# A hybrid transformer layer on eight cores: the order of every engine's instructions from another model of time

## The edit

The list of operations, their buffers and dependences stay as they are, and so do the priorities set by hand. The scheduler gets another model of time. Each compute operation now has an occupancy (how long it holds its engine) apart from its latency, and edges between engines have latencies of their own. DMAs have a time by the bytes and the length of a row, with a queue for each issuing engine. TensorE runs at half speed in the model where little was streamed in the stretch before, and VectorE operations with two SBUF inputs take longer while GpSimd works. Where TensorE's best ready operation is tiny (under 0.03 us of streaming) and little was streamed lately, the scheduler takes a dense one if its priority is within 60 us. The formulas for costs change too.

```diff
-    def op(self, eng, fn, reads, writes, cost, table=None):
+    def op(self, eng, fn, reads, writes, cost, table=None, slow=False):
+
         o = Op(len(self.ops), eng, fn, False)
-        o.cost, o.table, o.prio = cost, table, self.prio
+        o.occ = {PE: cost, ACT: max(cost - 0.115, 0.09), DVE: max(cost - 0.088, 0.07), POOL: max(cost - 0.05, 0.05), SP: cost}[eng]
+        o.cost = cost + 0.165 if eng == PE else cost
+        o.table, o.prio, o.slow = table, self.prio, slow
         self.ops.append(o)
...
-    def dma(self, eng, fn, semkey, reads, writes, nbytes, is_output=False, after=()):
+    def dma(self, eng, fn, semkey, reads, writes, nbytes, is_output=False, after=(), rowb=4096):
         o = Op(len(self.ops), eng, fn, True)
         o.nbytes, o.prio = nbytes, self.prio
-        o.cost = 2.5 + nbytes / 290e3
+        o.rowb = rowb
+        o.cost = 3.5 + dma_time(nbytes, rowb)
...
-        def lat(d, o):
...
         bl = [0.0] * len(ops)
         for o in reversed(ops):
-            m = 0.0
+            m = o.cost
             for s_ in o.succ:
-                v = bl[s_.idx] + lat(o, s_)
+                v = bl[s_.idx] + edge(o, s_)
                 if v > m:
                     m = v
-            bl[o.idx] = o.cost + m
+            bl[o.idx] = m
         pr = [bl[o.idx] + o.prio for o in ops]
-        pend = {e: [] for e in ENGS}
...
+        return Sim(ops).run(lambda o: -pr[o.idx])
...
+CLKWIN = 3.4133
+def dma_time(nbytes, rowb):
+    return max(nbytes / rowb * (0.022 + rowb / 27100.0) / 15.5, nbytes / 340e3)
+def edge(d, o):
+    if d.is_dma:
+        return d.cost
+    if d.eng == o.eng:
+        if o.eng == PE and not o.is_dma:
+            return d.occ
+        return d.cost if o.eng != PE else d.occ
+    if o.is_dma:
+        return d.cost + (0.6 if o.eng == POOL else 0.13)
+    if o.eng == PE:
+        return d.cost + 0.15
+    if o.eng == POOL:
+        return d.cost + (0.2 if d.eng == ACT else 0.14)
+    return d.cost + 0.1
+class Sim:
...
+    def full_clock(self, t):
+
+        w = int(t / CLKWIN + self.phase)
+        return self.stream.get(w - 1, 0.0) >= 0.33 * CLKWIN
+
+    def note_stream(self, o):
+        w = int(o.start / CLKWIN + self.phase)
+        self.stream[w] = self.stream.get(w, 0.0) + o.stream
+        self.recent *= math.exp(-(o.start - self.recent_t) / 2.0)
+        self.recent_t = o.start
+        self.recent += o.stream / 2.0
+
+    def place(self, o):
+        e = o.eng
+        st = self.start_of(o)
+        if o.table is not None and o.table != self.table:
+            self.table = o.table
+            self.loads += 1
+            st += 1.3
+        o.start = st
+        if o.is_dma:
+            self.t[e] = st + (0.85 if e == POOL else 0.42)
+            s0 = max(st + (2.3 if e == POOL else 1.3), self.pipe, self.queue[e])
+            self.pipe = s0 + dma_time(o.nbytes, o.rowb)
+            self.queue[e] = self.pipe
+            o.fin = self.pipe + 1.3
+            done = o.fin
+        else:
+            extra = 0.0
+            if o.slow and self.pool_busy > st:
+                extra = 0.45 * o.cost
+            if e == PE:
+                if not self.full_clock(st):
+                    extra += o.stream
+                    self.halves += 1
+                self.note_stream(o)
+            self.t[e] = st + o.occ + extra
+            o.fin = st + o.cost + extra
+            done = None
...
+    def run(self, key):
...
+            pick = None
+            if e == ACT and a[0][2].table not in (None, self.table):
+                for ent in sorted(a)[:40]:
+                    if ent[2].table in (None, self.table) and ent[0] < a[0][0] + TABWAIT:
+                        pick = ent
+                        break
+            if pick is not None:
+                a.remove(pick)
+                heapq.heapify(a)
+                o = pick[2]
+            elif e == PE and a[0][2].stream < 0.03 and self.recent * math.exp(-(t - self.recent_t) / 2.0) < 0.6:
+                for ent in sorted(a)[:200]:
+                    if ent[2].stream > 0.05 and ent[0] < a[0][0] + 60.0:
+                        pick = ent
+                        break
+                if pick is not None:
+                    a.remove(pick)
+                    heapq.heapify(a)
+                    o = pick[2]
+                else:
+                    o = heapq.heappop(a)[2]
+            else:
+                o = heapq.heappop(a)[2]
+            for s_ in self.place(o):
...
     def mm(out, lhsT, rhs, start, stop):
         n_ = fs(rhs)
-        c = max(0.027, 0.004 + n_ * 0.000414) * (4.0 if rhs.dtype == F32 else 1.0)
-        return P.op(PE, lambda e: e.matmul(out, lhsT=lhsT, rhs=rhs, start=start, stop=stop), [lhsT, rhs], [out], c)
+        c = max(0.027, 0.004 + n_ * 0.000414) if rhs.dtype != F32 else max(0.27, 0.1 + n_ * 0.00167)
+        o = P.op(PE, lambda e: e.matmul(out, lhsT=lhsT, rhs=rhs, start=start, stop=stop), [lhsT, rhs], [out], c)
+        o.stream = n_ / 2400.0 * (2.0 if rhs.dtype == F32 else 1.0)
+        return o
 
     def vcost(eng, out, ins):
         n_ = fs(out)
         if eng == POOL:
-            return 0.07 + n_ * 0.00225
-        if n_ <= 16:
-            return 0.12
+            return 0.08 + n_ * 0.00222
         if any(inps(a) for a in ins):
             return 0.15 + n_ * 0.00105
-        if all(a.dtype == BF16 for a in list(ins) + [out]):
-            return 0.1 + n_ * 0.00085
-        return 0.1 + n_ * (0.0015 if len(ins) > 1 else 0.00105)
+        if n_ <= 16:
+            return 0.2
+        if len(ins) > 1:
+            return 0.15 + n_ * (0.0009 if out.dtype == BF16 else 0.00116)
+        return 0.15 + n_ * 0.00088
+
+    def vslow(eng, ins):
+        return eng == DVE and len(ins) > 1 and not any(inps(a) for a in ins)
 
...
     def tr(out, in_):
-        return P.op(PE, lambda e: e.transpose(out=out, in_=in_, identity=ident_f), [in_, ident_f], [out], 0.13)
+        o = P.op(PE, lambda e: e.transpose(out=out, in_=in_, identity=ident_f), [in_, ident_f], [out], 0.13)
+        o.stream = 0.107
```

More of the change, by code:

```diff
@@ L34 @@
     __slots__ = ("idx", "eng", "fn", "is_dma", "dsem", "dval", "deps", "inc", "cval", "cost", "fin", "npend", "succ", "start",
-                 "aps", "table", "prio", "nbytes", "out")
+                 "aps", "table", "prio", "nbytes", "out", "occ", "slow", "rowb", "stream")
     def __init__(self, idx, eng, fn, is_dma):
@@ L41, in __init__ @@
         self.start, self.aps, self.table, self.prio, self.nbytes, self.out = 0.0, None, None, 0.0, 0, False
+        self.occ, self.slow, self.rowb, self.stream = 0.3, False, 4096, 0.0
 class Prog:
@@ L259, in schedule @@
-        self.est_total = max(o.fin for o in ops)
-        return order
+        return Sim(ops).run(lambda o: -pr[o.idx])
     def emit(self, stack):
@@ L265, in emit @@
         self.order = order
+        self.est_total = max(o.fin for o in self.ops)
         esem = {e: stack.enter_context(nc.semaphore("c_" + e)) for e in ENGS}
@@ new lines, with __init__, start_of, replay @@
+class Sim:
+    def __init__(self, ops):
+        self.ops = ops
+        self.npend = [len(o.deps) for o in ops]
+        self.ready = [0.0] * len(ops)
+        self.t = {e: 0.0 for e in ENGS}
+        self.order = {e: [] for e in ENGS}
+        self.table = "S"
+        self.loads = 0
+        self.pipe = 0.0
+        self.queue = {POOL: 5.5, SP: 3.0}
+        self.pool_busy = 0.0
+        self.stream = {}
+        self.recent, self.recent_t = 1.0, 0.0
+        self.halves, self.phase = 0, 0.0
+    def full_clock(self, t):
[7 more added lines that the diff above has]
+        self.recent += o.stream / 2.0
+    def start_of(self, o):
+        return max(self.t[o.eng], self.ready[o.idx])
+    def place(self, o):
[25 more added lines that the diff above has]
+            done = None
+        if e == POOL and not o.is_dma:
+            self.pool_busy = o.fin
+        self.order[e].append(o)
+        out = []
+        for s_ in o.succ:
+            r = done if o.is_dma else o.fin - o.cost + edge(o, s_)
+            if r > self.ready[s_.idx]:
+                self.ready[s_.idx] = r
+            self.npend[s_.idx] -= 1
+            if self.npend[s_.idx] == 0:
+                out.append(s_)
+        return out
+    def run(self, key):
+        pend = {e: [] for e in ENGS}
+        avail = {e: [] for e in ENGS}
+        for o in self.ops:
+            if self.npend[o.idx] == 0:
+                heapq.heappush(pend[o.eng], (0.0, o.idx, o))
+        done, n = 0, len(self.ops)
+        while done < n:
+            best = None
+            for e in ENGS:
+                p, a = pend[e], avail[e]
+                while p and p[0][0] <= self.t[e]:
+                    rt, idx, o = heapq.heappop(p)
+                    heapq.heappush(a, (key(o), idx, o))
+                if a:
+                    t = self.t[e]
+                elif p:
+                    t = p[0][0]
+                else:
+                    continue
```

(49 more changed lines are left out.)

## The program it belongs to

```python
sh1, sc1, g1, sh2, sc2, g2 = split(silu(cond) @ w_ada + b_ada, 6)   # per sequence, so few columns
h = x * (1 + sc1) + sh1
q, k, v, g, z, xbc, dt_raw = split(h @ w_in)                        # 1024 -> 3592
o_ret = silu(g) * rms_norm(bidir_scan(rope(q), rope(k), v))         # 4 heads, fixed decays, both directions
xs, B, C = split(silu(depthwise_conv(xbc)))                         # 5 taps
y = bidir_scan(C, B, xs * dt) + d_skip * xs                         # 8 heads, decays from dt
o_ssd = rms_norm(y * silu(z)) * ssd_norm_w
x = layer_norm(ALPHA * x + g1 * (concat(o_ret, o_ssd) @ w_out))
h2 = x * (1 + sc2) + sh2
x = layer_norm(ALPHA * x + g2 * ((silu(h2 @ w_gate) * (h2 @ w_up)) @ w_down))   # inner width 2816
```

## Where the time went without the edit

| what | value |
|---|---|
| times of two runs | 757.46 and 832.76 us, median 795.11 |
| the profiled execution | 757.28 us, span of its slowest core 756.2 us |
| spans of the 8 cores | 749.4 to 756.2 us |
| TensorE busy | 697.6 us, 92% of the span, 4406 matmuls |
| VectorE, ScalarE, GpSimd busy | 364.9, 329.2 and 258.1 us |
| granted TensorE clock, mean by core | 0.969 to 0.977 of full speed |
| chain of waits, by engine | PE 83%, DMA 6%, issue 4%, ACT 3%, DVE 2%, POOL 1% |

### Profiler output for the unedited kernel

How to read it: one execution, slowest core, us unless ns; L and a number is a source line. 1 busy time by engine, 2 the same in 40 slices (tenths; PEclk the granted TensorE clock), 3 DMA queues, 4 the chain that set the end, 5 groups by cost and what they waited for, 6 DMA issues and landing times.

```text
span 756.2 us, 13080 instructions; the slowest of 8 cores (749.4 to 756.2 us)
## 1 busy us (share of the span) xinstructions
PE 697.6 (92%) x4406; PEld 365.1 (48%) x4406; DVE 364.9 (48%) x747; ACT 329.2 (44%) x626; POOL 258.1 (34%) x243
## 2 busy tenths in 40 slices
PE   0489999999999998997989999999999999999995
PEld 0346455655565553555544544444444444444442
DVE  1337216344689989477676312122112211078766
ACT  1238449668787465968586311111111110032211
POOL 4011230076565868867949930200000000000000
PEclk9899899899999999998999999999999999999998
DMA  7899931229374094993014982794443230322121
GB/s 162 136 257 138 175 63 21 37 50 140 64 103 68 1 160 123 263 182 113 1 29 56 159 120 24 92 109 56 56 56 56 41 54 18 63 104 113 56 83 57
DMA packets 62321, 69.21 MB, mean 92 GB/s; under 512 B 6160, under 2 KB 51888, under 8 KB 62256
## 3 DMA queue, kind: packets, MB, share of 16 engines
q0 software_dynamic: 46752, 38.36, 37.8%
q1 hardware_dynamic: 15504, 30.01, 12.3%
HBM read 98.32 MB, written 8.40 MB: 141 GB/s over the span
## 4 chain that ended last, share of the span: by engine, by line
PE 83%; DMA 6%; issue 4%; ACT 3%; DVE 2%; POOL 1%; ACTq 0%; DVEq 0%; SPq 0%; POOLq 0%
PE psum L440 81%; DMA arena<-w_in 4%; ACT arena L454 3%; PE psum L507 2%; DMA arena<-x 1%; POOL arena L474 1%; DVE arena L474 1%; DVE arena L481 1%; DVE arena L486 1%; ACT L454 0%; POOL arena L501 0%; DVE arena L491 0%; DVE psum L474 0%; ACTq L329 0%; DVEq L329 0%
## 5 line engine op out<-in xcount | busy, mean ns | idle before, releaser
L440 PE MATMUL psum<-arena 128*128 128x512 bf16 (+7 forms) x4200 | 670.7, 318 | 41.5 <-DMA arena<-w_ada 22.2
L440 PEld LDWEIGHTS psum<-arena 128*128 128x128 bf16 (+2 forms) x4200 | 339.1, 100 | 366.6 <-issue 69.4
L454 ACT ACTIVATE arena<-psum 128x512 bf16<-128x512 f32 (+2 forms) x228 | 128.6, 588 | 238.3 <-PE psum L440 227.3
L474 POOL TENSOR_TENSOR arena<-arena 128x512 bf16<-128x512 bf16 (+3 forms) x154 | 199.1, 1315 | 91.8 <-ACT arena L454 38.7
L454 ACT ACTIVATE arena<-arena 128x512 bf16<-128x512 f32 (+7 forms) x256 | 133.5, 545 | 137.3 <-DVE arena L486 68.9
L474 DVE TENSOR_TENSOR arena<-arena,psum 128x512 bf16<-128x512 bf16 (+3 forms) x115 | 83.8, 737 | 220.9 <-PE psum L440 201.0
L474 DVE TENSOR_TENSOR arena<-psum,arena 128x512 f32<-128x512 f32 (+3 forms) x116 | 71.8, 632 | 34.7 <-PE psum L440 30.3
L454 ACT ACT_TABLE_LOAD x34 | 43.6, 1283 | 26.3 <-PE psum L440 16.8
L474 DVE TENSOR_TENSOR psum<-psum,arena 128x512 f32<-128x512 f32 x56 | 37.3, 693 | 27.6 <-PE psum L440 21.4
L454 ACT ACTIVATE arena<-psum,arena 128x512 bf16<-128x512 f32 (+1 forms) x48 | 33.4, 707 | 21.4 <-PE psum L440 18.0
L507 PE MATMUL psum<-arena 128*128 128x128 f32 (+2 forms) x206 | 34.1, 305 | 8.2 <-ACT arena L454 3.9
(11 more groups left out here) (19 smaller groups left out, 67.6 us busy)
## 6 DMA issues: line engine op xcount, KB each, us to landing
arena<-w_ada POOLq DMA_DIRECT2D x12, 1024.0 KB, 18.4
arena<-x SPq DMA_DIRECT2D x6, 1024.0 KB, 14.4
arena<-w_in POOLq DMA_DIRECT2D x6, 1024.0 KB, 12.8
arena<-x SPq DMA_DIRECT2D x12, 512.0 KB, 5.7
arena<-w_gate POOLq DMA_DIRECT2D x11, 512.0 KB, 8.2
arena<-w_up POOLq DMA_DIRECT2D x11, 512.0 KB, 8.5
y<-arena SPq DMA_DIRECT2D x11, 512.0 KB, 2.6
arena<-w_down POOLq DMA_DIRECT2D x5, 1024.0 KB, 10.3
```

Of the source, the lines that this page charges most:

```text
L440: return P.op(PE, lambda e: e.matmul(out, lhsT=lhsT, rhs=rhs, start=start, stop=stop), [lhsT, rhs], [out], c)
L454: return P.op(ACT, lambda e: e.activation(out=out, in_=in_, func=func, **kw), [in_] + [v_ for v_ in (bias, scale) if isap(v_)], [out] + ([ ...
L474: return P.op(veng(eng), lambda e: e.tensor_tensor(out=out, in0=in0, in1=in1, op=op), [in0, in1], [out], vcost(eng, out, [in0, in1]))
```

## Timing with the edit

Run time went up by 0.68%.

The new order is slower: a median of 761.78 us over 11 runs (760.9 at best), against 756.76 us for the kernel before. The ratio is 1.0068, with a 95% interval of 1.0057 to 1.0079: slower by 0.7%, clear of the noise. Medians over all runs hold some in which one die ran at a lower clock; the ratios leave these out.

What follows compares the result with a forecast made beforehand. TensorE was taken to bound the kernel, 697.6 of 756.2 us busy. Winning about half of 29 us of idle time and lost clock, 14 us, off the profiled 757.3 us gave 743 us, range 728 to 758.

Steps and rivals of the forecast that it cites:

- the waits for weights at the start: Start of the kernel: two waits, 22.2 and 5.6 us, set by data arrival and load order; nothing counted there.
- 29 us of idle time and lost clock before 400 us: Before 400 us: 14.8 us idle in the scans, 13.0 us of clock, 1.5 us other idle; some microseconds overlap.
- the half: Before 400 us: truer latencies and the tiny-product rule win about half of 29 us, 14 us; scan recurrence keeps the rest.
- The idle time of the scans: Scans, 250 to 400 us: TensorE idle 14.8 us, counted in the 29 us of which about half should be won.
- The clock: Where tiny products come in bunches before 400 us, the clock falls: 13.0 us lost, partly the same microseconds as idle.
- five stretches: Clock loss of 3.0 us in 60:80, 3.5 in 100:150, and 1.5, 1.5, 3.5 in the scans between 250 and 400.
- The strongest way to the other side: Scans: dense work drawn forward is missing later, doubling 14.8 us idle with nothing won, 772 us; slower given 0.11.
- The dense end: After about 400 us: TensorE practically always busy at granted clock 1.00, so no order can help there.

## Afterwards

### Why the prediction was wrong

The prediction said 743 us, a gain of 14, and the time was 761.8, a loss of 5 and outside its range of 728 to 758.

**The step that failed: the waits for weights at the start were counted as nothing.** The argument was that the arrival of the data and the order of the loads fix them. For the two waits that the prediction named this held: they were 27.8 us before (22.2 and 5.6) and 27.4 after (21.9 and 5.5). But the new order made a wait that was not there before, behind two later loads of `w_ada`, and this is the main cause of the loss. These loads arrive nearly as before: issued near 43 us, they took 16.3 and 21.9 us to land before and 15.6 and 21.5 after. What changed is where their products stand. A list scheduler builds its own estimate of the arrival into the order of an engine that takes its instructions in turn. The old model was early too, by 2.5 to 3 us: it had the two loads land at 56.8 and 64.0 us, and the trace at 59.9 and 66.5. Its order had room for that: the first tiny products stood behind 24 transposes and started at 61.1 us, with no wait. The new model had the loads land at 53.1 and 59.5 us, 5 to 6 us ahead of the trace's 58.2 and 65.1, and the products of two slots were woven among the transposes. TensorE then waited 3.94 us with runnable transposes behind the blocked product, its clock fell to 0.50 during the wait, and the woven rest ran at that clock for 6 us. The weaving itself costs little (below); the wait and the clock that it took away cost most of it. When TensorE had streamed 72,000 columns of operands, near 78 us, the kernel was 9.3 us behind the one before. With nothing changed but the model's landing time of these two loads (6 us later, which moves 277 TensorE, 29 ScalarE and 61 VectorE operations of that stretch and none after it), the kernel took 754.8 us: 7.0 us less than the new kernel, and 0.38% less than the one before.

The Trainium skill, DMA: Bandwidth & Descriptors, section "Anatomy of one DMA — SWDGE (gpsimd) path", gives 2.0 us plus the bytes over 436 GB/s for one DMA, which for the 1024 KB of one such load would be an estimate of 4.4 us; the trace has 15.6 and 21.5 us, with other loads under way, and the measurement decides. The new model, which queues a load behind those ahead of it, has 15.7 and 21.3.

**The size of the gain was wrong too.** The prediction counted 29 us of idle time and lost clock before 400 us and expected half of it, 14 us. With the wait above taken out and the order of before put back from the scans on, both at once, the kernel took 752.4 us, 0.7% or about 5 us less than the one before. So even without the two losses the new model wins a good third of what was forecast. No row stood behind the half.

**The idle time of the scans was expected to halve; it stayed.** Between 250 and 400 us it was 14.8 us before and 15.7 after, so the truer latencies in the model did not lower it. With the order of before put back from 288 us on and nothing else, the kernel took 760.9 us, a ratio to before of 1.0039 against 1.0068, so the new order from there on costs about 2 us. Which of its waits does so was not isolated.

**The clock was right in kind, and wrong in place.** The prediction summed 13.0 us lost to the clock in five stretches. The 3.5 us in 100 to 150 us came back entirely, and the 1.5 us in 250 to 300 as well. But 60 to 80 went from 3.0 to 5.2 and 300 to 350 from 1.5 to 3.5, so the five still lose 12.2 us.

**The strongest way to the other side was the wrong one.** It blamed the rule that puts dense products between tiny ones, for pulling work forward that the scans would lack. Without that rule the new kernel took 775.0 us, about 12 us more by the ratios to before (1.0224 against 1.0068). The rule is the best part of the change: from 72,000 to 516,000 streamed columns TensorE needs 209.5 us with it and 223.2 without.

**The dense end was right.** The prediction left out everything after about 400 us. From 720,000 streamed columns on, at 395 to 399 us, the kernel took 349.7 us before and 350.7 after.

### What to carry to other kernels

When an order is computed from a model, look first at the operations that wait for DMAs: on an engine that takes its instructions in turn, an arrival estimated too early blocks everything behind it, ready or not. Compare the model's issue and landing times with those of the trace before trusting an order, above all where tiny products with late weights stand among work that is ready. Even where the data alone set the end of a wait, its cost is not fixed: the order decides what stands behind it.

### What the runs showed of the hardware

Weaving f32 transposes with two-column bf16 products is nearly free at full clock. A row of 24 transposes took 3.13 us, 0.13 us each, and a row of 32 tiny products held TensorE from 61.10 to 61.91 us, 0.025 us each. In the woven stretch from 58.51 to 60.77 us, at a clock of 1.00, 11 transposes and 26 tiny products took 2.26 us, where these prices give 11 x 0.13 + 26 x 0.025 = 2.08 us. At a clock of 0.50 the woven transposes started 0.34 us apart (17 starts from 65.37 to 70.75 us). What was dear was the wait of 3.94 us and the clock after it.

A higher mean clock, 0.979 against 0.971 on the slowest core, went with a longer span, because the clock that was won lay elsewhere than the wait that was added.
